# Value products of a stick-breaking attention in batches of four steps, with four weight buffers and three row copies

### What is the reference?

```python
def stick_breaking_block(q, k, v, q_pos, k_pos):
    z = jnp.einsum('bthd,bshd->bhts', q, k) * (SB_HEAD_DIM ** -0.5)
    mask = k_pos[None, :] < q_pos[:, None]
    log_fail = jnp.where(mask, jax.nn.log_sigmoid(-z), 0.0)
    after = lax.cumsum(log_fail, axis=3, reverse=True) - log_fail
    a = jnp.where(mask, jnp.exp(jax.nn.log_sigmoid(z) + after), 0.0)
    return jnp.einsum('bhts,bshd->bthd', a, v)
...
h = rms_norm(x, g_pre) @ w_in          # split into q, k, v, z_A, HGRN2 inputs and gates
```

### What was edited?

The value products leave the end of the even steps. From step 6 on, at every fourth step (6, 10, ..., 26), TensorE makes those of steps n-6 to n-3 together, ahead of the sums of step n-2. There are four `Aw` buffers instead of three, and three `zr` rows instead of four; ScalarE's copy into `zr` of step n therefore waits for the low part of the carried row of step n-3 (`s_Sl`), where it waited for that of step n-4.

```diff
-        zr = [take(f"zr{i}", [P, QW])[0] for i in range(4)]
-        Aw = [take(f"Aw{i}", [P, QW])[0] for i in range(3)]
+        zr = [take(f"zr{i}", [P, QW])[0] for i in range(3)]
+        Aw = [take(f"Aw{i}", [P, QW])[0] for i in range(4)]
...
+                    if n >= 6 and n % 4 == 2:
...
+                        pe.wait_ge(s_a, NS * p + n - 2)
+                        if diagonal(n - 3):
+                            pe.wait_ge(s_am, DIAGS * p + diagonals_until(n - 3))
+                        for m in range(n - 6, n - 2):
+                            wd, j, h = STEPS[m]
+                            c0, r = first_col(m), slice(DH * h, DH * h + DH)
...
+                            nc.tensor.matmul(OB[r, c0:QW], v_nat[:, j * P + DH * h:j * P + DH * h + DH], Aw[m % 4][:, c0:QW],
+                                             start=(j == 4 * wd + 3), stop=(j == 0), skip_group_check=True).then_inc(s_av, 1)
                     if 2 <= n <= NS + 1:          # the sums of step n-2
...
-                    if n >= 4 and n % 2 == 0:     # behind the sums, at the end of the step
...
-                        for h in range(2):
-                            r = slice(DH * h, DH * h + DH)
-                            nc.tensor.matmul(OB[r, c0:QW], v_nat[:, j * P + DH * h:j * P + DH * h + DH],
-                                             Aw[(n - 4 + h) % 3][:, c0:QW], start=(j == 4 * wd + 3), stop=(j == 0),
-                                             skip_group_check=True).then_inc(s_av, 1)
...
-                            need(act, s_Sl, SUMS * p + (sums_until(n - 4) if n >= 4 else 0))
-                            nc.scalar.activation(zr[n % 4][0:1, row_col(n):QW], ZB[n % 4][0:1, row_col(n):QW], ACT.Copy)
+                            need(act, s_Sl, SUMS * p + (sums_until(n - 3) if n >= 3 else 0))
+                            nc.scalar.activation(zr[n % 3][0:1, row_col(n):QW], ZB[n % 4][0:1, row_col(n):QW], ACT.Copy)
...
-                        need(act, s_av, t - 2)
+                        need(act, s_av, t - 3)
```

More of the change, by code:

```diff
@@ L292, in build @@
         RT = [take(f"RT{h}", [P, QW], F32R)[0] for h in range(2)]
-        zr = [take(f"zr{i}", [P, QW])[0] for i in range(4)]
-        aw_o = off[0] + 4 * QW
-        Aw = [take(f"Aw{i}", [P, QW])[0] for i in range(3)]
+        zr = [take(f"zr{i}", [P, QW])[0] for i in range(3)]
+        aw_o = off[0] + 2 * 4 * QW
+        Aw = [take(f"Aw{i}", [P, QW])[0] for i in range(4)]
         place = over(bt_o)
@@ L702, in _ @@
                         product(4 + 8 * p + x // 9, x // 3 % 3, x % 3)
+                    if n >= 6 and n % 4 == 2:
+                        if n == 6:
+                            need(pe, s_oc, 3 * p)
+                            pe.wait_ge(s_te, 6 * p + 3)
+                        pe.wait_ge(s_a, NS * p + n - 2)
[4 more added lines that the diff above has]
+                            c0, r = first_col(m), slice(DH * h, DH * h + DH)
+                            if j == 4 * wd + 3 and h == 0:
+                                need(pe, s_gA, 2 * p + wd)
+                            nc.tensor.matmul(OB[r, c0:QW], v_nat[:, j * P + DH * h:j * P + DH * h + DH], Aw[m % 4][:, c0:QW],
+                                             start=(j == 4 * wd + 3), stop=(j == 0), skip_group_check=True).then_inc(s_av, 1)
                     if 2 <= n <= NS + 1:
@@ L727, in _ @@
                         product(4 + 8 * p + x // 9, x // 3 % 3, x % 3)
-                    if n >= 4 and n % 2 == 0:
[L729 to L738, removed]
-                        for h in range(2):
-                            r = slice(DH * h, DH * h + DH)
-                            nc.tensor.matmul(OB[r, c0:QW], v_nat[:, j * P + DH * h:j * P + DH * h + DH],
-                                             Aw[(n - 4 + h) % 3][:, c0:QW], start=(j == 4 * wd + 3), stop=(j == 0),
-                                             skip_group_check=True).then_inc(s_av, 1)
                     for w12 in ended(B_PIECES[n - 2]) if n >= 2 else ():
@@ L1136, in _ @@
                         act.wait_ge(s_cum, t + 1)
-                        need(act, s_av, t - 2)
+                        need(act, s_av, t - 3)
                         if m < 2:
                             need(act, s_hg, 3 * p)
-                        nc.scalar.activation(Aw[m % 3][:, c0:QW], ZB[m % 4][:, c0:QW], ACT.Exp).then_inc(s_a, 1)
+                        nc.scalar.activation(Aw[m % 4][:, c0:QW], ZB[m % 4][:, c0:QW], ACT.Exp).then_inc(s_a, 1)
                     if n < NS and tile_rank(n) > 0:
@@ L1148, in _ @@
                         act.wait_ge(s_S, SUMS * p + sums_until(m))
-                        nc.scalar.activation(RT[STEPS[m][2]][0:1, cols], zr[m % 4][0:1, cols], ACT.Copy).then_inc(s_Sh, 1)
+                        nc.scalar.activation(RT[STEPS[m][2]][0:1, cols], zr[m % 3][0:1, cols], ACT.Copy).then_inc(s_Sh, 1)
                     for c, w in late:
@@ L1336, in later_row @@
                 cols = slice(row_col(m), QW)
-                row = zr[m % 4][0:1, cols]
+                row = zr[m % 3][0:1, cols]
                 dve.wait_ge(s_a, NS * p + m + 1)
@@ L1344, in later_row_low @@
                 dve.wait_ge(s_Sh, SUMS * p + sums_until(m))
-                V.tensor_tensor(RT[h][32:33, cols], zr[m % 4][0:1, cols], RT[h][0:1, cols].bitcast(F32),
+                V.tensor_tensor(RT[h][32:33, cols], zr[m % 3][0:1, cols], RT[h][0:1, cols].bitcast(F32),
                                 ALU.subtract).then_inc(s_Sl, 1)
@@ L1748, in _ @@
                         pool.wait_ge(s_a, NS * p + m + 1)
-                        G.tensor_tensor(Aw[m % 3][:, c0:c0 + P], Aw[m % 3][:, c0:c0 + P], causal, ALU.mult).then_inc(s_am, 1)
+                        G.tensor_tensor(Aw[m % 4][:, c0:c0 + P], Aw[m % 4][:, c0:c0 + P], causal, ALU.mult).then_inc(s_am, 1)
                     for w12 in ended(B_PIECES[n]):
```

### What did one profiled run look like?

How to read it: one execution, slowest core, us unless ns; L and a number is a source line. 1 busy time by engine, 2 the same in 40 slices (tenths; PEclk the granted TensorE clock), 3 DMA queues, 4 the chain that set the end, 5 groups by cost and what they waited for, 6 DMA issues and landing times.

```text
span 1112.7 us, 16695 instructions
## 1 busy us (share of the span) xinstructions
PE 1065.6 (96%) x6302; PEld 982.2 (88%) x6302; DVE 657.2 (59%) x1139; ACT 572.3 (51%) x1263; POOL 154.8 (14%) x148
## 2 busy tenths in 40 slices
PE   3999999999999999999999999999999999999995
PEld 2898778998778998778998779999999999999994
DVE  7856698377798377798287798246413221352117
ACT  4447885267884367784367885445032223252222
POOL 2211103012103011102011112000201100121220
PEclk9999999999999999999999999999999999999998
DMA  7024022115021124021124021134111111111144
GB/s 251 7 73 135 20 75 78 41 46 174 20 95 58 41 71 148 20 95 58 42 96 123 20 95 62 38 108 181 39 52 43 39 38 38 57 39 38 39 190 170
DMA packets 41455, 84.86 MB, mean 76 GB/s; under 512 B 2080, under 2 KB 22176, under 8 KB 41248
## 3 DMA queue, kind: packets, MB, share of 16 engines
q1 hardware_dynamic: 40800, 81.43, 22.3%
q10 hardware_dynamic: 576, 2.36, 0.6%
HBM read 67.27 MB, written 16.52 MB: 75 GB/s over the span
## 4 chain that ended last, share of the span: by engine, by line
PE 70%; DVE 12%; ACT 12%; issue 4%; DMA 1%; SPq 0%; ACTq 0%; DVEq 0%
PE bank L629 49%; PE bank L918 9%; DVE E L1487 4%; ACT SPH L1144 3%; ACT E L1132 3%; ACT E L1127 2%; DVE E L1491 1%; PE bank L711 1%; PE bank L741 1%; DVE xw L1459 1%; DVE SPL L1499 1%; DVE wl L1282 1%; DVE RT L1345 1%; ACT RT L1149 1%; PE bank L815 1%
## 5 line engine op out<-in xcount | busy, mean ns | idle before, releaser
L629 PE MATMUL bank<-xl,wh 128*128 128x384 f32 x1344 | 457.2, 340 | 6.8 <-DVE xl L1455 6.8
L629 PE MATMUL bank<-xh,wh 128*128 128x384 f32 x1344 | 455.9, 339 | 5.3 <-ACT xh L1099 3.7
L629 PE MATMUL bank<-xh,wl 128*128 128x384 f32 x1344 | 457.8, 341 | 0.0
L629 PEld LDWEIGHTS bank<-xh,wh 128*128 128x128 f32 x1344 | 253.7, 189 | 13.2 <-issue 11.0
L629 PEld LDWEIGHTS bank<-xl,wh 128*128 128x128 f32 x1344 | 253.5, 189 | 11.6 <-DVE xl L1455 8.0
L629 PEld LDWEIGHTS bank<-xh,wl 128*128 128x128 f32 x1344 | 253.7, 189 | 4.8 <-issue 2.3
L1043 ACT ACTIVATE slot<-bank,ngate 128x384 f32<-128x384 f32 x48 | 27.7, 576 | 179.5 <-PE bank L629 176.9
L1280 DVE CAST wh<-wr 128x1024 fp32r<-128x1024 f32 x64 | 43.7, 683 | 102.5 <-PE bank L629 100.1
L1282 DVE TENSOR_TENSOR wl<-wr,wh 128x1024 fp32r<-128x1024 f32 x64 | 95.4, 1490 | 2.2
L1487 DVE SCALAR_TENSOR_TENSOR E<-E,bank 128x512 f32<-128x512 f32 (+3 forms) x96 | 53.1, 553 | 47.0 <-ACT E L1132 46.9
L1144 ACT ACTIVATE SPH<-E 128x512 fp32r<-128x512 f32 (+2 forms) x80 | 45.4, 567 | 53.8 <-DVE E L1491 35.4
(11 more groups left out here) (214 smaller groups left out, 1622.4 us busy)
## 6 DMA issues: line engine op xcount, KB each, us to landing
wr<-wch SPq DMA_DIRECT2D x64, 512.0 KB, 3.6
KTc<-ckT SPq DMA_DIRECT2D x4, 2048.0 KB, 8.9
Vc<-cv SPq DMA_DIRECT2D x4, 2048.0 KB, 8.1
xw<-xT SPq DMA_DIRECT2D x6, 768.0 KB, 9.8
graw<-gated SPq DMA_DIRECT2D x8, 576.0 KB, 7.7
xres<-xT SPq DMA_DIRECT2D x1, 4608.0 KB, 15.3
yT<-yb SPq DMA_DIRECT2D x6, 576.0 KB, 3.0
okT<-kT ACTq DMA_DIRECT2D x4, 576.0 KB, 3.0
```

The source lines that it names most:

```text
L629: i = nc.tensor.matmul(CH[n % 2][:, 0:WIN], weights[:, k, :], rows[:, k, w * WIN:(w + 1) * WIN], start=(m == 0), stop=(m == 23))
```

### How long did it take before?

| | before |
|---|---|
| time, median of 3 | 1113.57 us |
| time of the profiled execution | 1114.5 us |
| span of the profiled execution | 1112.7 us |
| mean granted TensorE clock | 0.994 of full |
| TensorE matmul busy | 1065.6 us (96%) |
| TensorE weight load busy | 982.2 us (88%) |
| VectorE busy | 657.2 us (59%) |
| ScalarE busy | 572.3 us (51%) |
| GpSimd busy | 154.8 us (14%) |
| chain that ended last | PE 70%, DVE 12%, ACT 12%, issue 4% |

### What was predicted before the run?

The ScalarE-VectorE loop was taken to set the pace in the attention stages, TensorE nearly as full. Row wait 10 us plus late sums 2 us minus dropped entries 2 us gave 10 us slower, 1123 us; range 1107 to 1136 us.

### Faster or slower?

The kernel now needs 3.0% more time.

The kernel after takes 1147.81 us (median of 4 runs, 1145.43 to 1147.96) against 1113.46 us before in the same comparison: a ratio of 1.0297, interval 1.0274 to 1.0319. The profiled execution is the fastest of the four (1145.43 us).

A forecast was written before the change was run, and what follows sets the result against it.

The forecast's parts named there:

- a row wait: ScalarE, ahead of the log: the row copy of step n waits for step n-3's low row, 0.41 us where read.
- a stall of TensorE: Value products placed where the sums stood wait for the last weights: TensorE stalls 1.1 us, 24 times at most.
- The following sums come later, but about when ScalarE wants them; TensorE can mostly catch up: Sums after the moved value products: the delay is mostly made good, counted as 2 us lost.
- ACT E <- PE: ScalarE's exp held by TensorE's sums: only 5.5 us in four stages, against VectorE's 46.9 us wait for ScalarE's log.
- 0.2 us as the mean, over about 17 steps: Row wait on ScalarE in each of four stages: 14 us, of which 10 us counted.
- the pacing loop: Attention stages: the loop between ScalarE and VectorE, said to set the pace more than TensorE does.
- I count 2 us as gained: TensorE: 24 fewer entries into and exits from value products, 0.35 us each, 8 us in all, 2 us counted.
- TensorE is the true limit: Rival: row wait eats only ScalarE's slack, 24 dropped switches give 8 us, 1105 us; chance of faster 0.22.

### Why was the prediction wrong?

Forecast were a slower kernel and 1123 us; measured were 1147.81 us. The direction was right, and so were the two things that the change adds, a row wait and a stall of TensorE. The cost of the value products' new place was put at 2 us; the whole change without the row wait costs 23.7 us, and that is the main cause: **the value products now stand in front of the sums in TensorE's queue, in most batches wait there for weights that are just being written, and make the sums late at the points where ScalarE stands ready for them.** With a fourth row copy, so that no row wait was left, the rest of the change took 1138.55 us against 1114.81. The place alone, with the pairs of the kernel before moved ahead of the sums and nothing else changed, took 1131.5 us against 1114.91, 16.6 us; what the batches of four add to it there, some 7 us, was not taken apart. The smaller cause is the missing row: three row copies alone took 1129.04 against 1114.91 us.

*"The following sums come later, but about when ScalarE wants them; TensorE can mostly catch up" (2 us).* This step failed. The stall was read well: 1.1 us, 24 times at most, is 26 us, and the trace of the kernel after has 19 stalls of 0.2 to 2.0 us, 25.8 us in all. (That the sums meet is partly luck: 17.4 us of them end with GpSimd's mask on the weights, which the forecast left out.) At most steps the forecast of what follows holds too: in a stage of the kernel with the fourth row, ScalarE's exps, measured against the kernel before, are 2.24 us late at step 10 and only 2.29 us at step 22. But the stall was read at one step in the middle of a window of queries, and the steps are not alike.

At step 10, the turn to the second window, the exp waits for the whole sums of step 8. Timeline of the kernel after at that step:

```profile
283.72 0.57 ACT L1139 ACTIVATE Aw<-bank 128x512 f32<-128x512 f32 x1
284.37 0.94 POOL L1748 TENSOR_TENSOR Aw<-Aw,k 128x128 f32<-128x128 f32 x1 [0.45 <-ACT Aw L1139]
285.46 1.72 PE L716 MATMUL bank<-Aw,v_nat 128*64 128x384 f32 x8 [1.35 <-POOL Aw L1748]
287.11 0.49 PE L726 MATMUL bank<-E,k 128*128 128x128 f32 x2
287.70 0.38 ACT L1126 ACTIVATE E<-bank 128x256 f32<-128x256 f32 x1 [1.79 <-PE bank L726]
```

Weights, mask, batch, sums and exp stand one behind the other. In the kernel before the same sums run ahead of the value products, and the exp waits for nothing:

```profile
275.65 0.57 ACT L1140 ACTIVATE Aw<-bank 128x512 f32<-128x512 f32 x1
276.30 1.32 POOL L1749 TENSOR_TENSOR Aw<-Aw,k 128x128 f32<-128x128 f32 x1 [1.01 <-ACT Aw L1140]
276.75 0.38 PE L711 MATMUL bank<-E,k 128*128 128x128 f32 x2
277.75 0.36 ACT L1127 ACTIVATE E<-bank 128x256 f32<-128x256 f32 x1
278.48 1.08 PE L741 MATMUL bank<-Aw,v_nat 128*64 128x512 f32 x4
```

Before, "ACT E <- PE" in the waits, 5.5 us in all four stages, was taken as the sign that the sums hold ScalarE next to never. They come from step 2 alone, 1.4 us four times. The exp of step 10 waited for nothing then, but it had only 0.6 us to give (from the sums' end at 277.13 to 277.75 us); after the change it waits 1.79 us, and all four stages have 8 such waits and 12.7 us.

At step 22 ScalarE copies no row, so it comes early to the weights of step 20, which need the whole sums. In the kernel with the fourth row:

```profile
330.80 0.57 ACT L1143 ACTIVATE Aw<-bank 128x512 f32<-128x512 f32 x1
332.27 1.94 PE L718 MATMUL bank<-Aw,v_nat 128*64 128x512 f32 x8
332.83 0.57 ACT L1128 ACTIVATE E<-bank 128x512 f32<-128x512 f32 x1
334.14 0.50 PE L728 MATMUL bank<-SPH,negtri_r 128*128 128x512 f32 x1
...
335.12 0.60 ACT L1143 ACTIVATE Aw<-bank 128x512 f32<-128x512 f32 x1 [1.06 <-PE bank L728]
```

Here the batch waited for no weights, which were done at 331.37 us: its own 1.94 us stand ahead of the sums, and ScalarE waits 1.06 us for them. The stage's end comes on top. By the exps' starts, the kernel with the fourth row loses 2.24 us at step 10, 1.07 at step 22 and 1.84 from step 23 to the next stage, 5.2 us in its second stage. The other stages lose 7.1, 5.3 and 7.5 us by the same measure (the last to the end of the kernel), so the four make up the growth of the span, 25.2 us (1112.7 to 1137.9). What the end costs with the batch ahead of the sums was not tried by itself. With every batch behind them and three row copies, splitting the last one into two pairs took 1128.8 instead of 1138.65 us.

*"0.2 us as the mean, over about 17 steps ... some three quarters fall on the pacing loop, 10 us."* The row wait was right in kind: 14 us were reckoned, and 10 us counted. Three row copies alone cost 14.1 us. That this meets the 14 us is partly luck, since it comes from 28 waits of 0.39 us, each of which costs ScalarE 0.5 us, and not from 68 of 0.2 us; the three quarters were wrong, since all of it falls on ScalarE's loop. Beside the rest of the change, about 9 us of it is left. The Trainium skill says, in "TensorE: Matmul & The Clock Gate", section "Architectural detail: the array is 16× 32×32, not 1× 128×128", that ScalarE and VectorE take their queues strictly in order. The trace of the kernel after agrees: one exp ends at 147.58 us, the row copy behind it starts at 147.92, and the log, which needs only the exp, comes after the copy at 148.42.

*"I count 2 us as gained" from 24 dropped entries.* Nothing was gained: with three row copies, batches of four behind the sums, the last one split, take 1128.8 us where pairs take 1129.04. The idle weight load did not go either: the load pauses again inside a batch, between its products, as it paused ahead of a pair. Idle time of the weight load ahead of the value products (L741; total us, times) in the kernel before, then with batches of four behind the sums, the last split:

```profile
  issue: 12.0, 48
```

```profile
  issue: 12.5, 52
```

*"TensorE is the true limit" as the way to 1105 us* was wrong: with three row copies alone TensorE only waits longer (its idle ahead of the scores for VectorE's row goes from 7.6 to 14.6 us), and the time goes with ScalarE.

### What carries over to other kernels?

An instruction in an in-order queue delays all that stand behind it: before moving work forward, look at what it waits for and at who is waiting for its followers. Check the slack at the irregular steps (the turn of a window, a step that skips an operation, the end of the stage), not at a typical one: a sum of waits over all steps does not show it. A buffer taken from one ring to lengthen another shortens that ring's slack by a whole step, so compare the new wait with the engine that sets the pace, and count all of it.

### What was not expected of the hardware?

Some stalls cost twice: after them TensorE's granted clock is halved for a while. The change with a fourth row copy, by windows of 2 us (us, busy us and number of PE, PEld, DVE, ACT and POOL, granted clock, DMA share, GB/s):

```profile
126.00:128.00 2.00, 0.32 (x6) 0.35 (x8) 1.15 (x3) 1.29 (x5) 0.46 (x1) 1.00 0.59 145
128.00:130.00 2.00, 2.00 (x11) 1.42 (x7) 1.03 (x3) 1.86 (x5) 0.00 (x0) 0.56 0.30 121
130.00:132.00 2.00, 2.00 (x9) 2.00 (x9) 1.45 (x3) 1.28 (x4) 0.46 (x1) 0.59 0.00 0
132.00:134.00 2.00, 2.00 (x13) 1.91 (x13) 1.24 (x2) 2.00 (x6) 0.00 (x0) 1.00 0.00 0
...
144.00:146.00 2.00, 0.88 (x4) 0.53 (x6) 1.89 (x4) 0.69 (x2) 0.98 (x1) 0.82 0.02 4
146.00:148.00 2.00, 2.00 (x6) 0.30 (x2) 1.75 (x3) 2.00 (x4) 0.00 (x0) 0.50 0.00 0
148.00:150.00 2.00, 2.00 (x10) 1.67 (x9) 0.69 (x1) 0.64 (x3) 0.00 (x0) 0.82 0.00 0
```

TensorE stood idle for most of 126 to 128 us; in the next two windows its clock is 0.56 and 0.59, for the most part the lower of its two levels (1.2 instead of 2.4 GHz), and then 1.00 again. The Trainium skill says, in "TensorE: Matmul & The Clock Gate", section "What's actually happening", that "the default state is throttled, and activity releases the throttle"; the rows agree. In the first stage, with drops here and at 144 to 150 us, ScalarE is 3.9 us late by step 22, in the second, without one, 2.3 us. Of the difference the second drop makes 1.36 us, which ScalarE waits at step 18 for sums that the second stage, after an equal stall, has in time:

```profile
149.41 0.60 ACT L1143 ACTIVATE Aw<-bank 128x512 f32<-128x512 f32 x1 [1.36 <-PE bank L728]
```

The fourth stage, with drops at the same steps, waits 1.36 us there too. A drop need not cost that much: the third stage has one, at 468 to 474 us, and is 2.5 us late by step 22.

The drops are also part of the 9.9 us that the whole last batch cost with all batches behind the sums (1138.65 us, and 1128.8 with the last one split). In the former kernel TensorE has no value products to make between the sums of the last two steps, waits 0.71 and 0.94 us, and then works at a granted clock of 0.69 and 0.50 (342 to 346 us). Timeline of that kernel, second stage:

```profile
340.33 0.50 PE L711 MATMUL bank<-SPH,negtri_r 128*128 128x512 f32 x1 [0.71 <-ACT SPH L1143]
341.77 0.50 PE L711 MATMUL bank<-RT,rows_r 128*128 128x512 f32 x1 [0.94 <-DVE RT L1344]
...
342.51 0.34 PE L629 MATMUL bank<-xh,wh 128*128 128x384 f32 x1
342.69 0.46 PE L629 MATMUL bank<-xl,wh 128*128 128x384 f32 x1
342.95 0.52 PE L629 MATMUL bank<-xh,wl 128*128 128x384 f32 x1
343.27 0.52 PE L629 MATMUL bank<-xh,wh 128*128 128x384 f32 x1
```

The products follow each other every 0.32 us instead of 0.17. At this end of stage the loss is 2.4 us, and at the third, with a drop too; at the end of the first stage, where the clock stayed at 1.00, it is 0.8 us. With the batch of step 10 alone moved ahead the ends of the first two stages, without a drop, lose 0.9 and 0.8 us, and that of the third, with one, 2.4 us. So a drop goes with some 1.6 us at an end of stage, and the three that the kernel with all batches behind has there would make about 5 of the 9.9 us, an estimate. That the drops are the cause is read from one trace of each kernel and was not tried by itself.
